# The second up-projection of a two-layer block: pairs 4 to 21 as a 2x2 block product with seven products

## The diff under test

Pairs 0 to 3 are computed as before. From pair 4 on, the weights of a pair (a and g columns, each with two halves of the 1024 input features) and the activations (two feature halves, two token halves of 256) are treated as 2x2 blocks, and the result is formed by seven block products of 4 x 3 matmuls with 256 token columns. VectorE forms the four combined activation operands T1 to T4 once and, for each pair, three weight sums and three sums of products; GpSimd forms the fourth weight sum and four low parts; ScalarE makes the high parts and moves three products out of PSUM. The raw weights of these pairs are read from the same ring of four slots, in the same amount. The fixed loops of ScalarE and VectorE are unrolled. The last pair's product with A22 stands inside the first block of the down-projection.

```diff
+        forms = {x: at(f"later_{x}", [P, KH, 2, H1], ar + 32768 + 8192 * (1, 2, 0, 3)[n], F32R)
+                 for n, x in enumerate(("T1", "T2", "T3", "T4"))}
...
+                def form_high(x, after):
+
+                    act.wait_ge(block_used.sem, after)
+                    act.wait_ge(*form_at.at(x, 0))
+                    copy(forms[x][:, :, 0, :], form_raw[x][:, :, :], dec_exp)
+
...
+                def later_pair(j):
+
+                    Ba, Bc, Bb = up_banks(j)
+                    later_evicted(1, j, sP1b, Ba, "C11")
+                    if j + 1 < FT:
+                        later_raw("A11", j + 1)
+                    if j > PLAIN:
+                        gate_activated(j - 1)
+                    later_evicted(5, j, sP5b, Bb, "C22")
+                    if j + 1 < FT:
+                        later_sum("S1", j + 1)
+                    later_sum("S3", j)
+                    later_raw("A22", j)
+                    later_evicted(6, j, sU2b, Ba, "C12")
+                    if j + 1 < FT:
+                        later_sum("S2", j + 1)
+                        later_raw("A12", j + 1)
+                        later_sum("S4", j + 1)
+                    else:
+                        high(s_down)
+                        hidden_high(0, 0)
+                    act.wait_ge(*combined1.at("C11", j))
+                    gate_taken(j, ps[:, Bc:Bc + 2, 0:H1])
...
-                    given = {hi_ready: 4, q.c_ready: 2, q.gel_ready: 2, q.a_taken: 2}
-                    for n in range(8):
-                        up(n, 0)
-                    with own.loop((N_UP - 12) // 4, given) as i:
-                        for n in range(8, 12):
-                            up(n, i)
-                    for n in range(N_UP - 4, N_UP - 1):
-                        up(n, 0)
-                    hidden_high(0, 0)
+                    up(0)
+                    form_high("T1", S_OUT1 + 7)
+                    up(1)
+                    up(2)
+                    form_high("T2", S_OUT1 + 8)
+                    up(3)
+                    form_high("T3", s_up + 4)
+                    up(4)
+                    form_high("T4", s_up + 1)
+                    up(5)
+                    later_sum("S2", PLAIN)
+                    later_sum("S4", PLAIN)
+                    later_raw("A12", PLAIN)
+                    up(6)
+                    later_raw("A11", PLAIN)
+                    later_sum("S1", PLAIN)
+                    up(7)
+                    for j in range(PLAIN, FT):
+                        later_pair(j)
+                    act.wait_ge(*done1.at(2, FT - 1))
                     hidden_high(1, 1)
-                    up(N_UP - 1, 0)
+                    gate_activated(FT - 1)
+                    act.wait_ge(*done1.at(4, FT - 1))
+                    high(s_down + 1)
...
+                def form_made(x):
+
+                    out = form_raw[x][:, :, :]
+                    first, hi_less, lo_more, lo_less = {
+                        "T1": ((0, FIRST), (0, SECOND_HALF), (0, FIRST), (0, SECOND_HALF)),
+                        "T2": ("T1", (KH, SECOND_HALF), None, (KH, SECOND_HALF)),
+                        "T3": ((KH, SECOND_HALF), (0, SECOND_HALF), (KH, SECOND_HALF), (0, SECOND_HALF)),
+                        "T4": ("T2", (KH, FIRST), None, (KH, FIRST))}[x]
+                    dve.wait_ge(*own.last())
+                    if lo_more is None:
+                        dve.scalar_tensor_tensor(out=out, in0=form_raw[first][:, :, :], scalar=-1.0,
+                                                 in1=operand_half(hi_less[0], 0, hi_less[1]),
+                                                 op0=ALU.mult, op1=ALU.subtract).then_inc(*own.one(dve_own))
+                    else:
+                        dve.tensor_tensor(out, operand_half(first[0], 0, first[1]), operand_half(hi_less[0], 0, hi_less[1]),
+                                          ALU.subtract).then_inc(*own.one(dve_own))
+                        dve.wait_ge(*own.last())
+                        dve.tensor_tensor(out, out, operand_half(lo_more[0], 1, lo_more[1]), ALU.add)\
+                           .then_inc(*own.one(dve_own))
+                    dve.wait_ge(*own.last())
+                    dve.tensor_tensor(out, out, operand_half(lo_less[0], 1, lo_less[1]), ALU.subtract)\
+                       .then_inc(*own.one(row_args))
...
+                def later_s1(j):
+
+                    left_half = later_raw(2 * j + 1, 0)
+                    dve.tensor_tensor(ps[:, 6, :], left_half, later_raw(2 * j + 1, 1), ALU.add).then_inc(*own.one(cum_ready))
+
+                def later_s2(j):
+
+                    dve.tensor_tensor(ps[:, 7, :], ps[:, 6, :], later_raw(2 * j, 0), ALU.add).then_inc(*own.one(cum_ready))
+
+                def later_s4(j):
+
+                    dve.tensor_tensor(ps[:, 6 if j > PLAIN else 2, :], ps[:, 7, :], later_raw(2 * j, 1), ALU.add)\
+                       .then_inc(*own.one(cum_ready))
...
+                def later_c22(j):
+
+                    Ba, Bc, Bb = up_banks(j)
+                    dve.wait_ge(*done1.at(7, j))
+                    dve.wait_ge(*evicted1.at("P5", j))
+                    dve.wait_ge(q.a_taken.sem, j + 1)
+                    dve.wait_ge(*own.last())
+                    dve.tensor_tensor(ps[:, Bc, 0:H1], ps[:, Ba, 0:H1], sP5b[:, :], ALU.add).then_inc(*own.one(gsc_ready))
+
+                def later_hidden(j):
+
+                    Ba, Bc, Bb = up_banks(j)
+                    dve.wait_ge(*done1.at(4, j))
+                    dve.wait_ge(q.gel_ready.sem, j + 1)
+                    dve.wait_ge(*own.last())
+                    dve.scalar_tensor_tensor(out=in_halves(hid_at(layer, j, 0, LAT, 2)), in0=ps[:, Ba:Ba + 2, 0:H1],
+                                             scalar=-1.0, in1=in_halves(gel1[:, j % 2, :]), op0=ALU.mult, op1=ALU.mult)\
+                       .then_inc(*own.one(q.g_taken))
+
+                def later_pair(j):
+
+                    if j > PLAIN:
+                        later_c22(j - 1)
+                    if j + 1 < FT:
+                        later_s1(j + 1)
+                    if j > PLAIN:
+                        gate_taps(j - 1)
+                        later_hidden(j - 1)
+                    if j + 1 < FT:
+                        later_low("S1", j + 1)
+                        later_s2(j + 1)
+                    later_c12(j)
+                    if j + 1 < FT:
+                        later_low("S2", j + 1)
+                        later_s4(j + 1)
+                    later_c11(j)
+                    if j + 1 < FT:
+                        later_low("S4", j + 1)
+                    else:
                         hidden_low(0, 0)
...
+                    form_made("T1")
+                    up(0)
+                    form_made("T2")
+                    form_low("T1")
+                    form_made("T3")
+                    form_low("T2")
+                    up(1)
+                    form_made("T4")
+                    form_low("T3")
+                    later_s1(PLAIN)
+                    later_s2(PLAIN)
+                    up(2)
+                    form_low("T4")
+                    later_low("S2", PLAIN)
+                    later_s4(PLAIN)
+                    later_low("S4", PLAIN)
+                    later_low("S1", PLAIN)
+                    up(3)
+                    for j in range(PLAIN, FT):
+                        later_pair(j)
+                    later_c22(FT - 1)
+                    gate_taps(FT - 1)
+                    hidden_low(1, 1)
+                    later_hidden(FT - 1)
...
+                def later_product(x, bank, operand, start):
+
+                    for i in every:
+                        for a, (wp, xp) in enumerate(PASSES):
+                            mm = pe.matmul(ps[:, bank, 0:H1], UNIT1[x][:, wp, tile(i)], operand(i, xp),
+                                           start=(start and i == 0 and a == 0), stop=(i == KH - 1 and a == 2),
+                                           skip_group_check=True)
+                    mm.then_inc(*own.one(product_done))
+
+                def form(x):
+                    return lambda i, xp: forms[x][:, i, xp, :]
+
+                def later_p4(j):
+
+                    pe.wait_ge(*from_pool1.at("A22", j))
+                    pe.wait_ge(*combined1.at("C22", j))
+                    if j == PLAIN:
+                        pe.wait_ge(*form_at.at("T4low", 0))
+                    later_product("A22", up_banks(j)[0], form("T4"), False)
+
+                def later_pair(j):
+
+                    Ba, Bc, Bb = up_banks(j)
+                    pe.wait_ge(*from_pool1.at("A11", j))
+                    pe.wait_ge(q.g_taken.sem, j - 1)
+                    later_product("A11", Ba, lambda i, xp: uf[:, i, xp, FIRST], True)
+                    pe.wait_ge(*sum_lo1.at("S1", j))
+                    if j == PLAIN:
+                        pe.wait_ge(*form_at.at("T3low", 0))
```

(130 more changed lines are left out.)

145 lines of the change are left out of this document (95 added, 50 removed).

## The program it belongs to

```python
def conv_ffn(u, w_up, conv_w, conv_b, w_down):
    a, g = jnp.split(u @ w_up, 2, axis=-1)          # u: 512 x 1024, w_up: 1024 x 5632
    pad = FFN_CONV // 2                             # three taps along the tokens
    a = lax.conv_general_dilated(a, conv_w[:, None, :].astype(a.dtype), (1,), [(pad, pad)],
                                 dimension_numbers=('NWC', 'WIO', 'NWC'), feature_group_count=D_FF) + conv_b
    return (jax.nn.gelu(a) * g) @ w_down
```

## Where the time went without the edit

| | before |
|---|---|
| device time, median of 3 | 1710.56 us (1709.84 to 1710.72) |
| the profiled execution's own time | 1708.19 us |
| its span in the profile | 1706.4 us |
| TensorE matmul busy | 1660.4 us (97%) |
| VectorE busy | 1055.1 us (62%) |
| ScalarE busy | 833.6 us (49%) |
| GpSimd busy | 599.8 us (35%) |
| mean granted TensorE clock | 0.992 |
| chain that ended last: TensorE, VectorE, ScalarE | 80%, 12%, 3% |

### Its profile

The page is one execution under the profiler, slowest core; times in us unless marked ns, Lnnn a source line. Parts: engine busy times, 40 slices in busy tenths (PEclk is TensorE's granted clock), DMA queues, the critical chain, the costliest instruction groups (busy, mean ns, idle before and its releaser), DMA issues.

```text
span 1706.4 us, 25548 instructions
## 1 busy us (share of the span) xinstructions
PE 1660.4 (97%) x9482; PEld 1431.2 (84%) x9482; DVE 1055.1 (62%) x1673; ACT 833.6 (49%) x1388; POOL 599.8 (35%) x320
## 2 busy tenths in 40 slices
PE   7999999998999999999999999999999999999997
PEld 2777888897889999999888889986668988888886
DVE  4779977667888888888657765245774622222114
ACT  3573444776465566555334453214884533334332
POOL 0223123453234444444333423332005334444444
PEclk9999999999999999999999999999999999999998
DMA  8423223443211223333733324364214213332231
GB/s 325 144 99 105 94 100 112 130 130 136 75 61 64 87 89 100 103 102 102 284 124 124 123 96 140 124 209 155 87 57 148 88 62 99 99 99 98 87 99 62
DMA packets 71226, 197.27 MB, mean 116 GB/s; under 512 B 6322, under 2 KB 27186, under 8 KB 69826
## 3 DMA queue, kind: packets, MB, share of 16 engines
q1 hardware_dynamic: 49268, 177.29, 30.5%
q10 hardware_dynamic: 21840, 18.40, 3.8%
HBM read 187.22 MB, written 8.45 MB: 115 GB/s over the span
## 4 chain that ended last, share of the span: by engine, by line
PE 80%; DVE 12%; ACT 3%; DMA 2%; issue 1%; POOL 1%; SPq 0%; DVEq 0%; ACTq 0%; POOLq 0%
PE ps L3402 19%; PE ps L2939 18%; PE ps L3559 6%; PE ps L3491 6%; PE ps L3047 5%; PE ps L2952 3%; PE ps L2938 3%; PE ps L3488 3%; PE ps L3352 2%; PE ps L3656 2%; PE ps L3635 2%; PE ps L3669 2%; PE ps L3053 1%; DVE raw L1822 1%; DMA raw<-in_weights 1%
## 5 line engine op out<-in xcount | busy, mean ns | idle before, releaser
L834 POOL TENSOR_TENSOR wsp<-raw,wsp 128x1024 fp32r<-128x1024 f32 x139 | 357.0, 2568 | 809.4 <-ACT wsp L947 808.9
L947 ACT ACTIVATE wsp<-raw 128x1024 fp32r<-128x1024 f32 x139 | 147.4, 1061 | 244.6 <-PE ps L2939 142.1
L2939 PE MATMUL ps<-uf,wsp 128*128 128x512 f32 x888 | 201.4, 389 | 0.0
L2939 PEld LDWEIGHTS ps<-uf,wsp 128*128 128x128 f32 x888 | 166.7, 188 | 34.6
L3491 PE MATMUL ps<-hsp,wsp 128*128 128x512 f32 x456 | 156.2, 395 | 0.5 <-DVE hsp L2662 0.5
L3402 PE MATMUL ps<-T,wun 128*128 128x384 f32 (+1 forms) x792 | 148.6, 340 | 4.1 <-DVE ps L1978 3.0
L2939 PE MATMUL ps<-u,wsp 128*128 128x512 f32 (+1 forms) x456 | 150.6, 367 | 0.0
L3402 PEld LDWEIGHTS ps<-T,wun 128*128 128x128 f32 x792 | 141.5, 190 | 4.8 <-issue 4.7
L2952 PE MATMUL ps<-wsp,u 128*128 128x512 f32 x576 | 132.8, 391 | 3.7 <-POOL wsp L834 2.7
L2952 PEld LDWEIGHTS ps<-wsp,u 128*128 128x128 f32 x576 | 107.7, 188 | 28.6 <-POOL wsp L834 3.4
L2938 PE MATMUL ps<-u,wsp 128*128 128x256 f32 (+1 forms) x408 | 125.1, 307 | 1.9 <-POOL wsp L834 1.9
(11 more groups left out here) (380 smaller groups left out, 3321.1 us busy)
## 6 DMA issues: line engine op xcount, KB each, us to landing
raw<-in_weights SPq DMA_DIRECT2D x281, 512.0 KB, 3.5
nab<-in_nabias ACTq DMA_DIRECT2D x32, 256.0 KB, 2.6
start_w<-in_start SPq DMA_DIRECT2D x6, 1024.0 KB, 20.0
hidden_scratch<-hid0a SPq DMA_DIRECT2D x16, 384.0 KB, 4.7
hid0a<-hidden_scratch SPq DMA_DIRECT2D x5, 768.0 KB, 6.8
h<-in_x SPq DMA_DIRECT2D x4, 768.0 KB, 9.5
mD<-rows_scratch ACTq DMA_DIRECT2D x12, 256.0 KB, 4.2
mqs<-rows_scratch ACTq DMA_DIRECT2D x12, 256.0 KB, 5.3
```

The costliest lines, as they stand in the source:

```text
L834: pool.tensor_tensor(w[:, 1, :], raw[:, raw_index(s) % 4, :], w[:, 0, :].bitcast(F32), ALU.subtract)\
L947: act.activation(split_of(s)[:, 0, :], raw[:, raw_s % 4, :], ACT.Copy).then_inc(*own.one(hi_ready))
L2939: mm = pe.matmul(lat, w, x_lat[:, k, xp, :], start=first, stop=last)
```

## Measured

The kernel now needs 2.3% more time.

| | before | after |
|---|---|---|
| device time, median | 1710.2 us (1708.54 to 1710.72) | 1746.7 us (1745.83 to 1750.07) |
| the profiled execution's own time | 1708.19 us | 1747.15 us |
| its span | 1706.4 us | 1745.4 us |
| TensorE matmul busy | 1660.4 us | 1661.5 us |
| VectorE / ScalarE / GpSimd busy | 1055.1 / 833.6 / 599.8 us | 1182.2 / 897.7 / 629.3 us |

The kernel became slower: ratio 1.0229, 95% interval 1.0214 to 1.0244. I had forecast 1717 us; even the upper end of my range, 1731 us, is passed. The span grew by 39.0 us.

The account below looks back on a forecast made before the run. The loop of VectorE and ScalarE was to bound the pairs: 1710.5 us before, plus 4 for 18 pairs and 4 for the start's stall, made 1718.5; the forecast said 1717 us, range 1698 to 1731.

Parts of the forecast that it names:

- TensorE's pace: In the 18 pairs: 84 matmuls of 256 columns take about 10.0 us a pair; 14 us gained if TensorE stays the bound.
- That VectorE and ScalarE would bind: In the 18 pairs: the loop of VectorE and ScalarE sets about 11.1 us a pair, 4 us more than before.
- one idle gap for the gelu: In each pair: VectorE is idle for 0.91 us between the taps and the product with g.
- The 0.4 us for ScalarE: In each pair: a product's eviction and the high parts queue behind the gelu, holding VectorE 0.4 us.
- Contention: In each pair: one GpSimd operation falls beside the taps and holds VectorE for another 1.0 us.
- The start: Ahead of pair 4: VectorE forms T1 to T4 in some 18 us; TensorE waits about 4 us for them.
- The junction: At the end of the stage, behind the pairs: nothing is gained, no cost counted.
- The way to the other side: Contention misses the taps, VectorE's loop stays near 10.1 us, TensorE binds: about 1701 us; faster by over 0.2% had chance 0.28.

## Looking back

### Why the prediction was wrong

The direction was right, the size was not: I had forecast about 6.5 us over the kernel before, and 36.5 us were measured (1746.7 against 1710.2 us, ratio 1.0229).

**The main cause.** The 18 pairs of the new stage were paced by a closed circle of waits that held no matmul: a weight block lands, VectorE makes the first weight sum from it and only then the two taps of the pair before, ScalarE applies the gelu and then makes high parts, GpSimd makes two low parts, and only the second of them frees the ring slot for the next transfer. A pair took 12.05 us on average, against 10.89 us in the kernel before. The chain of waits followed back through these pairs passes through such a transfer 12 times; in four other places it runs through matmuls, which the waits had slowed. With one exchange on VectorE, the taps ahead of the weight sum, the kernel took 1715.3 us in place of 1746.7, and the 18 pairs 184.6 us in place of 216.9. That exchange removes the wait for the block, the sum and the meeting of the taps with GpSimd from the circle together; how the 32 us divide among these three was not tried.

**TensorE's pace: nearly right.** I had taken 118 to 120 ns for a matmul of 256 columns, 10.0 us a pair and 14 us of gain if TensorE stayed the bound. With the circle cut, the pairs took 184.6 to 185.1 us against 196.1 us before, 11 us less; 1.4 us of this is the last pair's product with A22, which had only moved behind the stretch, so the gain is about 10 us. The mis-sized term is small: 84 matmuls took 10.3 us (123 ns each with the steps between products, 120 inside one) in place of 10.0. The Trainium skill, "TensorE: Matmul & The Clock Gate", section Back-to-back issue gap, has N / 2.4 + 2.5 ns at the full clock for a matmul taken alone; an estimate by it is 109 ns for 256 columns and 216 for 512. It adds that in a stream with weight loads this is too little for few columns and too much for 512. The traces have 120 and 226 ns, both above the formula, so at 512 columns they differ from the page. The measurement decides: the gain per pair is smaller than by that formula.

**That VectorE and ScalarE would bind: right in kind, and the step that failed.** The prediction summed VectorE's operations, one idle gap for the gelu and 1.0 us of contention to "about 11.1 us" a pair, "bound by the loop of VectorE and ScalarE", 4 us in all. Measured: 12.05 us a pair, 20.8 us in all. The 0.4 us for ScalarE was about the size (with the copy of product 5 ahead of the gelu a pair took 0.56 us less); what was missing was the rest of the way. The loop did not close inside these two engines. It ran on through GpSimd's low parts and the ring of four weight slots, and a transfer of 3.1 to 4.3 us stood in each turn of it. I had read the weight loads as unchanged in amount and never asked which operation frees a slot and what waits for the block that comes into it. VectorE's total was not the bound: it was busy for 149.4 of 216.9 us, and for 146.8 of 184.6 us with the taps ahead of the sum. With the sum behind the taps and the product with g as well, it was busy for the least, 134.4 us, and the kernel still took 1724.5 us, 9 us more than with the sum between them.

**Contention: right in size, wrong in role.** I had put one meeting with GpSimd a pair, 1.0 us. The first tap took 1.59 us in the median where it is 0.75 alone, and the two taps together 0.9 us more a pair in the mean. With the taps first, the weight sum meets GpSimd and takes 1.58 us in place of 0.70, and little is lost, since it lies in the time of the gelu. The Trainium skill, "SBUF — State Buffer", section SBUF: two separate sides, says that a VectorE operation with two SBUF inputs and a GpSimd operation that reads SBUF take a shared port pair as an exclusive lock, so that the one that comes second "fully blocks". The trace of the changed kernel agrees: a weight sum that began 0.3 us behind GpSimd's 1.29 us operation ended 0.56 us after that one's end, where it takes 0.70 us alone, and two operations of 1024 columns ended 1.08 us after GpSimd's, where they take 1.23 us alone.

**The clock: left out.** Some waits of TensorE also slowed what came after them, and the prediction had no term for it. Behind five of 16 waits, of 1.96 to 2.82 us, the granted clock fell to 0.50; behind the longest, 12 matmuls took 2.70 us in place of 1.44. Behind the other eleven, one of 2.54 us among them, 12 matmuls took at most 1.5 us. Of the 32 us that the circle cost, 25.9 us are waits; TensorE was busy for 191.0 us where it needs 183.7 with the circle cut, and these 7 us are what the lower clock cost.

**The start: too small by a factor of three.** I had said that TensorE waits about 4 us while VectorE forms T1 to T4. Measured: 12.7 us, of which 9.8 us are standing still and 2.8 us low clock. VectorE's work was estimated well, apart from contention: 18 us were forecast for ten operations and four low parts, 14 times 1.23 us is 17.2, and with two of them that met GpSimd and took over 3 us it was 21.2. But I had counted it against the first product of pair 4. It struck earlier: the taps of pair 1 stood behind it, the gelu behind the taps, and, with one of ScalarE's new copies (1.04 us) between, the high part of plain block 6 behind the gelu. With six of the ten operations left out, 5.1 of the 12.7 us came back. With the high parts of blocks 6 and 7 ahead of the gelus none came back: block 6 then waited 6.9 us for a PSUM bank behind the same taps. That the forming is a cause is shown; whether all of the 12.7 us is due to it stays open.

**The junction: forecast as nothing, measured 5.5 us.** The last pair's product with A22 moved behind the boundary (1.4 us at the full clock), and TensorE waited there 1.95 us for VectorE's low part of the hidden, which took 2.67 us beside a GpSimd operation (0.69 alone), then ran at a lower clock. With the copy out of PSUM ahead of the gelu and the taps ahead of the sum this part was 3.6 us. No run isolates its pieces.

The way to the other side, TensorE bound again and "about 1701 us", named the right bound for the 18 pairs, but was wrong for the rest: with both orders changed the kernel took 1713.8 us, with 11.0 us less in the pairs and 16.3 us more at their two ends. So in the best order tried the seven products still did not pay here: 1.0036 of the kernel before, interval 1.0022 to 1.005.

### What to carry to other kernels

When an engine's work moves onto others that run in fixed order, write down the circle that runs through all of them, buffer release and transfer included, and compare its turn with the time of the main engine; busy totals do not show it. In each queue, put first what another engine waits for, and use the time of that wait for work that nobody needs at once, above all for work that will meet contention. A setup of some 20 us for an 18-step gain of 0.6 us a step has to be hidden completely, or it eats the gain.

### What the runs showed of the hardware

- A matmul of 256 columns with its own weight load went every 120 ns at the full clock inside a product (123 ns over 84 of them), one of 512 columns every 226 ns, so halving the columns cost 6 to 9% of time for the same work. Of the eighth that seven products save, about 10 of 196 us were left.
- In the middle of dense work the granted clock fell to 0.50 behind five of 16 waits, of 1.96 to 2.82 us, and not behind the other eleven, of 0.28 to 2.54 us. The length of the wait just before doesn't tell them apart, and the runs don't show what does. With the copy moved alone, where the longest wait of this kind was 2.1 us, the mean clock of the pairs was 0.98 against 0.96.
- A VectorE operation with both inputs in SBUF that met a running GpSimd operation ended 0.54 to 0.57 us after that one at 512 columns (0.69 to 0.75 us alone) and 1.08 to 1.09 us after it at 1024 columns (1.23 us alone). This held for every such meeting between 1345 and 1612 us of the changed kernel and of the one with the taps first, whether it began 0.0 or 1.4 us behind the GpSimd operation.
- The same 512 KB weight load took 3.1 us in one turn and 4.3 us in another, from issue to landing. The runs don't show why.
